# RMSNorm ahead of the projections: rows scaled on VectorE and transposed on TensorE, in place of products with a scaled diagonal

### Which function is being tuned?

```python
def rms_norm(x, g):
    xf = x.astype(jnp.float32)
    y = xf * lax.rsqrt(jnp.mean(xf * xf, axis=-1, keepdims=True) + NORM_EPS)
    return (y * g.astype(jnp.float32)).astype(x.dtype)

def reference(x, ...):
    for l in range(DEPTH):                      # 2
        h = rms_norm(x, norm_mix[l])
        z = h @ w_in[l]
        ...
        x = x + o @ w_out[l]
        h = rms_norm(x, norm_ffn[l])
        x = x + peer_ffn(h, peer_w_q[l], ...)   # starts with h @ w_q
    return rms_norm(x, norm_final)
```

### What was edited?

VectorE scales the rows of x themselves, in two halves of 512 channels for each token tile, and TensorE transposes them (four chunks wait for a half). The scaled rows lie where the squares were written. The low of weight part 1 moves from between the residual sums to between the lows of chunks 3 and 4, the lows of parts 2 and 3 move behind all chunks; that of part 0 now comes after both sums. On ScalarE the casts of parts 2 and 3 move likewise, part 2 between the chunks and part 3 behind them. SP is told at the layer's end only when TensorE's last product is done (a wait in ScalarE's program).

```diff
--- before.py
+++ after.py
@@ -232,8 +232,7 @@
         HOT = [v.bitcast(F16).rearrange("p (m n) -> p m n", m=16) for v in (ht_flat[:, 0:1024], ht_flat[:, 1024:2048], HOTX[:, :])]
         GATEH = HOTX[:, 0:128].bitcast(F16)
         DECODE = PS[:, 0:4, :].rearrange("p b n -> p (b n)").rearrange("p (m u n) -> p m u n", m=8, u=16)
-        DIAG = HOTX[:, 768:1024].rearrange("p (t n) -> p t n", t=NT)
-        SQUARES = [HN, BIG[:, 0:NT * D].rearrange("p (t d) -> p t d", t=NT)]
+        SCALED = [HN, BIG[:, 0:NT * D].rearrange("p (t d) -> p t d", t=NT)]
         FROW = BIG[:, 0:D]
         YOUT = BIG[:, D:D + NT * D].rearrange("p (t d) -> p t d", t=NT)
 
@@ -248,7 +247,7 @@
         outw_landed = sem("outw_landed")
         keys_landed = sem("keys_landed")
         sumsq_ready, rms_ready, rstd_ready, rstd_turned = sem("sumsq_ready"), sem("rms_ready"), sem("rstd_ready"), sem("rstd_turned")
-        diag_ready, h_turned, h_hi, h_lo = sem("diag_ready"), sem("h_turned"), sem("h_hi"), sem("h_lo")
+        row_ready, h_turned, h_hi, h_lo = sem("row_ready"), sem("h_turned"), sem("h_hi"), sem("h_lo")
         proj_out = sem("proj_out")
         mixed = sem("mixed")
         zeros_ready = sem("zeros_ready")
@@ -456,10 +455,10 @@
             def turn_h(k):
 
                 for t in range(NT):
-                    pe.wait_ge(diag_ready, NT * k + t + 1)
                     for c in range(DC):
-                        mm = pe.matmul(PS[:, 4 - 4 * k + c // 2, c % 2 * S + t * P:c % 2 * S + (t + 1) * P], X[:, t, c * P:(c + 1) * P], DIAG[:, t, :],
-                                       start=True, stop=True)
+                        if c % 4 == 0:
+                            pe.wait_ge(row_ready, 2 * (NT * k + t) + c // 4 + 1)
+                        mm = pe.transpose(PS[:, 4 - 4 * k + c // 2, c % 2 * S + t * P:c % 2 * S + (t + 1) * P], SCALED[k][:, t, c * P:(c + 1) * P], ident)
                         if t == NT - 1 and c % 2 == 1:
                             mm.then_inc(h_turned, 1)
 
@@ -1032,7 +1031,7 @@
             def squares(k, t, f):
 
                 a = 8 * k + 2 * t + f
-                act.activation(SQUARES[k][:, t, f * 512:(f + 1) * 512], X[:, t, f * 512:(f + 1) * 512], ACT.Square, accum_out=STAT[:, a:a + 1]).then_inc(sumsq_ready, 1)
+                act.activation(SCALED[k][:, t, f * 512:(f + 1) * 512], X[:, t, f * 512:(f + 1) * 512], ACT.Square, accum_out=STAT[:, a:a + 1]).then_inc(sumsq_ready, 1)
 
             def root(k, t):
 
@@ -1044,9 +1043,9 @@
 
                 act.activation(STAT[:, 62:63], KONST[:, 0:1], ACT.Sqrt)
 
-            def h_split(col, k):
-
-                for c in range(DC):
+            def h_split(col, k, first, last):
+
+                for c in range(first, last):
                     if c % 2 == 0:
                         act.wait_ge(h_turned, 4 * k + c // 2 + 1)
                     act.activation(HTH[:, c, :], PS[:, 4 - 4 * k + c // 2, c % 2 * S:(c % 2 + 1) * S], ACT.Identity, scale=COLS[:, col + c:col + c + 1]).then_inc(h_hi, 1)
@@ -1202,12 +1201,15 @@
                     squares(0, t, f)
                 root(0, t)
             act.wait_ge(first_landed, 32)
-            for m in range(4):
+            for m in range(2):
                 first_split(m)
             for l in range(L):
                 steps[0] = 0
                 act.wait_ge(first_landed, 32 * l + 32)
-                h_split(C_MIX, 0)
+                h_split(C_MIX, 0, 0, 4)
+                first_split(2)
+                h_split(C_MIX, 0, 4, DC)
+                first_split(3)
                 w_split_in(1)
                 act.wait_ge(go, l + 1)
                 def gates_of_decay():
@@ -1350,9 +1352,12 @@
                     root(1, t)
                     if t == 0:
                         landed(N_IN)
-                    for m in range(2 * t, 2 * t + 2):
-                        w_high(N_IN, m)
-                h_split(C_FFN, 1)
+                        for m in range(2):
+                            w_high(N_IN, m)
+                h_split(C_FFN, 1, 0, 4)
+                w_high(N_IN, 2)
+                h_split(C_FFN, 1, 4, DC)
+                w_high(N_IN, 3)
                 w_split(N_IN + 1)
                 for g in range(PH):
                     act.wait_ge(*group_done(Q_LOAD + g))
@@ -1440,10 +1445,11 @@
                         continue
                     if t == 0:
                         act.wait_ge(first_landed, 32 * l + 64)
-                    for m in range(2 * t, 2 * t + 2):
-                        act.wait_ge(v_done, 256 - 3 + m)
-                        first_split(m)
+                        for m in range(2):
+                            act.wait_ge(v_done, 256 - 3 + m)
+                            first_split(m)
                 if l < L - 1:
+                    act.wait_ge(v_done, 256)
                     act.sem_inc(arrived, 1)
 
 
@@ -1470,15 +1476,17 @@
                 dve.reciprocal(STAT[:, m + 2:m + 3], STAT[:, m:m + 1]).then_inc(rstd_turned, 1)
                 dve.wait_ge(rstd_turned, NT * k + t + 1)
 
-            def scaled_diagonal(k, t):
+            def scaled_rows(k, t):
 
                 m = 8 * k + 4 + t
                 inverse_norm(k, t)
-                dve.tensor_scalar(DIAG[:, t, :], ident, STAT[:, m + 2:m + 3], None, ALU.mult).then_inc(diag_ready, 1)
-
-            def h_lows(col, k):
-
-                for c in range(DC):
+                for f in range(2):
+                    s = slice(f * 512, (f + 1) * 512)
+                    dve.tensor_scalar(SCALED[k][:, t, s], X[:, t, s], STAT[:, m + 2:m + 3], None, ALU.mult).then_inc(row_ready, 1)
+
+            def h_lows(col, k, first, last):
+
+                for c in range(first, last):
                     dve.wait_ge(h_hi, DC * k + 2 * (c // 2) + 2)
                     dve.scalar_tensor_tensor(HTL[:, c, :], PS[:, 4 - 4 * k + c // 2, c % 2 * S:(c % 2 + 1) * S], COLS[:, col + c:col + c + 1],
                                              HTH[:, c, :].bitcast(F32), ALU.mult, ALU.subtract).then_inc(h_lo, 1)
@@ -1951,13 +1959,17 @@
 
 
             for t in range(NT):
-                scaled_diagonal(0, t)
-            w_lows(0)
+                scaled_rows(0, t)
+            w_low(0, 0)
             dve.wait_ge(rows_made, 2 * TOPK)
             for l in range(L):
                 steps[0] = 0
                 dve.wait_ge(first_landed, 32 * l + 32)
-                h_lows(C_MIX, 0)
+                h_lows(C_MIX, 0, 0, 4)
+                w_low(0, 1)
+                h_lows(C_MIX, 0, 4, DC)
+                for m in range(2, 4):
+                    w_low(0, m)
                 w_lows(1)
                 dve.wait_ge(go, l + 1)
                 for g in range(4):
@@ -2010,12 +2022,14 @@
                         dve.wait_ge(res_done, 4 + 2 * t + f)
                         xs = X[:, t, f * 512:(f + 1) * 512]
                         dve.tensor_tensor(xs, xs, PS[:, 4 + 2 * t + f, :], ALU.add).then_inc(res_out, 1)
-                        if t == 1:
-                            w_low(N_IN, f)
-                    scaled_diagonal(1, t)
+                    if t == 1:
+                        w_low(N_IN, 0)
+                    scaled_rows(1, t)
+                h_lows(C_FFN, 1, 0, 4)
+                w_low(N_IN, 1)
+                h_lows(C_FFN, 1, 4, DC)
                 for m in range(2, 4):
                     w_low(N_IN, m)
-                h_lows(C_FFN, 1)
                 for i in range(N_IN + 1, len(SPLIT)):
                     w_lows(i)
                 topk()
@@ -2056,17 +2070,15 @@
                         dve.tensor_tensor(xs, xs, PS[:, 2 * t + f, :], ALU.add).then_inc(peer_out, 1)
                         if l == L - 1:
                             final_products(t, f)
-                        elif t == 1:
-                            w_low(0, f)
                     if l == L - 1:
                         inverse_norm(0, t)
                         ys = YOUT[:, t, 512:1024]
                         dve.tensor_scalar(ys, ys, STAT[:, 6 + t:7 + t], None, ALU.mult).then_inc(y_ready, 1)
                     else:
-                        scaled_diagonal(0, t)
+                        if t == 1:
+                            w_low(0, 0)
+                        scaled_rows(0, t)
                 if l < L - 1:
-                    for m in range(2, 4):
-                        w_low(0, m)
                     dve.sem_inc(arrived, 1)
 
 
```

### What did one profiled run look like?

The page is one execution under the profiler, slowest core; times in us unless marked ns, Lnnn a source line. Parts: engine busy times, 40 slices in busy tenths (PEclk is TensorE's granted clock), DMA queues, the critical chain, the costliest instruction groups (busy, mean ns, idle before and its releaser), DMA issues.

```text
span 2031.5 us, 47094 instructions
## 1 busy us (share of the span) xinstructions
PE 2004.8 (99%) x15668; PEld 1826.5 (90%) x15668; DVE 1418.3 (70%) x3066; ACT 1334.5 (66%) x3148; POOL 391.7 (19%) x348
## 2 busy tenths in 40 slices
PE   8999999999999999999999999999999999999998
PEld 8996999999999888888899969999999998888886
DVE  6863589688887666666678534997888876666666
ACT  6740566899999555555576324669999985555554
POOL 0331066422222000000004300763222220000000
PEclk9999999999999999999999999999999999999999
DMA  6421545444444566555543124454444445555554
GB/s 237 136 83 63 168 162 173 164 165 162 165 161 159 190 208 228 199 191 188 200 150 125 65 86 163 166 186 156 164 158 163 165 166 186 193 199 186 193 199 155
DMA packets 49621, 336.75 MB, mean 166 GB/s; under 512 B 5760, under 2 KB 8448, under 8 KB 9600
## 3 DMA queue, kind: packets, MB, share of 16 engines
q1 hardware_dynamic: 49536, 335.62, 48.3%
HBM read 334.54 MB, written 1.05 MB: 165 GB/s over the span
## 4 chain that ended last, share of the span: by engine, by line
PE 95%; DVE 2%; ACT 2%; issue 0%; DMA 0%; ACTq 0%; DVEq 0%
PE ps L886 12%; PE ps L887 12%; PE ps L888 12%; PE ps L916 11%; PE ps L917 11%; PE ps L918 11%; PE ps L477 3%; PE ps L478 3%; PE ps L479 3%; PE ps L816 2%; PE ps L896 1%; PE ps L897 1%; PE ps L493 1%; PE ps L495 1%; PE ps L494 1%; PE ps L610 1%
## 5 line engine op out<-in xcount | busy, mean ns | idle before, releaser
L886 PE MATMUL ps<-h_t_hi,expert_hi 128*128 128x256 f32 x2048 | 590.7, 288 | 0.3
L887 PE MATMUL ps<-h_t_lo,expert_hi 128*128 128x256 f32 x2048 | 578.5, 282 | 0.0
L888 PE MATMUL ps<-h_t_hi,expert_lo 128*128 128x256 f32 x2048 | 578.3, 282 | 0.0
L2079 POOL TENSOR_TENSOR expert_lo<-w_ring,expert_hi 128x512 fp32r<-128x512 f32 x204 | 286.2, 1411 | 704.6 <-ACT expert_hi L1106 703.8
L886 PEld LDWEIGHTS ps<-h_t_hi,expert_hi 128*128 128x128 f32 x2048 | 391.7, 191 | 1.2 <-ACT ps L1117 0.6
L916 PE MATMUL ps<-expert_hi,act_hi 128*128 128x512 f32 x1008 | 392.2, 389 | 0.0
L917 PE MATMUL ps<-expert_lo,act_hi 128*128 128x512 f32 x1008 | 392.1, 389 | 0.0
L918 PE MATMUL ps<-expert_hi,act_lo 128*128 128x512 f32 x1008 | 392.1, 389 | 0.0
L887 PEld LDWEIGHTS ps<-h_t_lo,expert_hi 128*128 128x128 f32 x2048 | 392.0, 191 | 0.0
L888 PEld LDWEIGHTS ps<-h_t_hi,expert_lo 128*128 128x128 f32 x2048 | 391.6, 191 | 0.0
L1106 ACT CAST expert_hi<-w_ring 128x512 fp32r<-128x512 f32 x512 | 307.8, 614 | 85.5 <-PE ps L888 66.4
(11 more groups left out here) (321 smaller groups left out, 3113.3 us busy)
## 6 DMA issues: line engine op xcount, KB each, us to landing
w_ring<-u_t SPq DMA_DIRECT2D x128, 1024.0 KB, 4.9
w_ring<-v_t SPq DMA_DIRECT2D x128, 1024.0 KB, 4.9
w_ring<-w_in SPq DMA_DIRECT2D x30, 1024.0 KB, 5.0
w_ring<-w_q SPq DMA_DIRECT2D x16, 1024.0 KB, 4.9
w_ring<-w_out SPq DMA_DIRECT2D x6, 1024.0 KB, 4.9
big<-xconst SPq DMA_DIRECT2D x14, 238.0 KB, 7.4
big<-w_out SPq DMA_DIRECT2D x2, 1024.0 KB, 5.0
big<-keys SPq DMA_DIRECT2D x2, 1024.0 KB, 4.9
```

What stands on the lines that cost most here:

```text
L886: pe.matmul(o, w_hi[:, c, :], HTH[:, d, :], start=d == 0, stop=False)
L887: pe.matmul(o, w_hi[:, c, :], HTL[:, d, :], start=False, stop=False)
L888: mm = pe.matmul(o, w_lo[:, c, :], HTH[:, d, :], start=False, stop=d == DC - 1)
L2079: pool.tensor_tensor(EL[:, m % 4, :], RING[:, m // 4, (m % 4) * 512:(m % 4 + 1) * 512], EH[:, m % 4, :].bitcast(F32), ALU.subtract).then_i ...
```

### How long did it take before?

| what | value |
|---|---|
| time, median of 3 runs (lowest to highest) | 2032.61 us (2032.51 to 2033.39) |
| the profiled execution: its time, its span | 2033.31 us, 2031.5 us |
| granted TensorE clock, mean | 0.999 |
| TensorE busy (PE) | 2004.8 us, 99% |
| VectorE busy (DVE) | 1418.3 us, 70% |
| ScalarE busy (ACT) | 1334.5 us, 66% |
| TensorE's share of the chain that ended last | 95% |
| transposes elsewhere in the kernel (line 562), 12 of them: matmul, weight load, median | 272 ns, 140 ns |
| products with DIAG (line 461), 128 records for 64 products: matmul, weight load, median | 275 ns, 192 ns |

### Did it help?

Change in run time: +0.52%.

| | before | changed |
|---|---|---|
| median of 6 interleaved runs | 2033.23 us (2032.51 to 2033.81) | 2041.89 us (2037.74 to 2052.49) |
| ratio, 95% interval | 1 | 1.0052 (1.0039 to 1.0065) |
| profiled execution: time, span | 2033.31 us, 2031.5 us | 2038.28 us, 2036.5 us |
| mean granted TensorE clock, profiled | 0.999 | 0.997 |

The change costs 8.7 us (2041.89 - 2033.23), where the prediction's sum had 1.6 us. The runs are also no longer alike: before they lie within 1.3 us, after within 15 us. The longest runs have the lowest clock: 0.997 and 0.995 at 2038.28 and 2037.74 us, 0.994 at 2042.20, 0.991 at 2049.34, 0.989 at 2052.49.

The account below looks back on a forecast made before the run. TensorE was taken as the bound, busy for 99% of the span. Losing 2.4 us at three norms and gaining 0.8 us at the start summed to +1.6 us, 2034.2 us; 2034.0 us was held likeliest, range 2030.5 to 2036.0 us.

Parts of the forecast that it names:

- the prediction's sum: Whole kernel: +2.4 us at three norms inside the run and -0.8 us at the start, +1.6 us, giving 2034.2 us.
- 0.8 us gained at the start: First norm: ScalarE begins 1.6 us earlier, of which the interleaved lows take 0.8 back, so -0.8 us.
- 0.8 us lost at each of the three norms inside the run: Later norms: lows of weight parts, among and behind the chunks' lows, delay TensorE; about 0.8 us each, +2.4 us.
- the shorter turn: Head of each norm: transposes take about half of the products' 2.05 us, but only some 0.3 us is on the path.
- the turn of tile 1 starts: Head of each norm: VectorE writes two 128x512 pieces instead of one diagonal, so the last token tile turns some 0.2 us later.
- ScalarE starts: Head of each norm: ScalarE starts on the first pair of chunks, so quicker transposes save only some 0.3 us on the path.
- At the start of the run ScalarE began: First norm: two casts instead of four and quicker transposes let ScalarE begin near 11.1 us instead of 12.69, 1.6 us earlier.
- the w_low taken from between the residual sums: Head of each norm: its removal saves about 0.6 us, but two longer scalings ahead of the sums leave nothing.
- The rival that was named: Each norm: shorter turn worth its whole 1 us, interleaved lows hidden, 2028.5 us; chance 0.05 for faster.
- The step that failed: Whole kernel: the change acts only through four short TensorE stops, one at each norm's head; no size for anything else.

### Why was the prediction wrong?

The forecast was 2034.0 us (2030.5 to 2036.0), a change within 0.2% as likeliest: 0.8 us gained at the start, 0.8 us lost at each of the three norms inside the run, 1.6 us in sum. The kernel took 2041.89 us against 2033.23, a ratio of 1.0052.

**The main cause: the change makes TensorE's program shorter, and TensorE, which is the bound, loses its clock and stands.** With TensorE kept at work by a second turning of tile 0 at the norms inside the run, the changed kernel took 2034.9 us at a clock of 0.999, which is 1.6 us over before and inside the range. The other 7 us were in no term of the sum. They have two parts, and the filling removes both at once: it holds the clock and moves the code.

**The clock at the norms, about 2 us.** The forecast counted the shorter turn (1.09 us for 2.05) as a gain or as nothing. But TensorE does less between two waits: at the norm between the layers 2.35 us of standing, 1.09 us of transposes, 1.03 us of standing. Its granted clock then goes to 1.2 GHz, and its products start 0.21 us apart instead of 0.12 for some 3.4 us. With plain products of 2.05 us in the place of the transposes, and the later rows and interleaved lows kept, the clock was 0.999 in ten of ten runs. So the shorter turn is the cause, by its work and by the longer waits that it leaves, which were not told apart. It is not the place of the code: with 64 idle instructions in front the clock fell all the same. The price is read from the kernel whose program was moved by 64 places: no stand, clock falling at the norms, 2038.77 us, less up to 2.0 us of later start, so 2036.8 us or a little more. That is some 1.9 us over the 2034.9 us of the kernel with the clock held; by the residual sums it is 1.5 us. All of this 1.5 us lies at the one norm where its clock was low for 6.8 us; at the other two, with 3.4 us, it lost nothing. The changed kernel's two traces lost 0 to 0.9 us at each fall of 3.4 us and 1.7 us at the one of 6.8. That a short fall is this cheap fits VectorE's lows, 0.4 us a chunk, which pace these products anyway; no run shows it apart. The Trainium skill (TensorE: Matmul & The Clock Gate, Part 1: The HAM clock gate) has activity releasing the throttle and names waits as what brings it back. The traces agree in the main; but in one of them the same waits, 1.99 and 0.89 us at the first layer's second norm, left the clock at 1.00. The same page (Part 4: PE-mode transpose) says that transposes do not count as busy in the same way. Here they did: with sixteen transposes as filling the clock was 0.998 or 0.999 in ten of eleven runs, and 1.00 at all three norms in the eleventh.

**A stand in the second layer's mixers, about 5 us of the median.** In the changed kernel TensorE stands 1.5 to 2.0 us amid 48 small products, with no semaphore to wait for, just after a 1 MB load of weights has filled the DMA engines. It then may run at 1.2 GHz for 17 us: that stretch cost 10.7 us in one execution (2047.08 us) and 3.5 us in another (2038.28 us). Seven of the 16 runs of the changed kernel are above 2047 us; the longest, up to 2052.49 us, have no trace. The stand comes from where the instructions lie. Transposes leave fewer instructions than float32 products (64 matmul and 64 weight-load records fewer in the whole run, 96 in all by the second layer's mixers), so all later ones move up. With 64 idle instructions in front of TensorE's program the stand was gone and two of twelve runs were long, though the clock still fell at the norms; at 256 places from the changed kernel it was back, ahead of the same product, though the clock at the norms held. The size is what remains: 2042.0 us (median of the 16 runs) less 2036.8 us. That it is the loading of instructions, kept waiting by the weight load, is argued and fits the traces. In the four traces with the stand, successive packets of one instruction queue land 7.4 to 8.1 us apart there (4.1 to 4.7 us in the kernel before, in the one with the filling by products and in the one moved by 64 places). The late packet lands as the weight load ends, at 1154.4 us in the changed kernel, and TensorE goes on 2.2 to 2.4 us behind it each time, at 1156.86 us there. Whose instructions the packet holds, the traces do not say. The Trainium skill (Runtime: NRT & Kernel Launch, Instruction fetch mechanics) has each engine fetch its code in blocks of 256 instructions and calls the cost mostly hidden. That the stand is back at 256 places, and not at 64, agrees with such blocks, as one case. The cost does not agree: 1.2 to 2.0 us here, and 9.0 us in the trace in which the clock fell behind it (by the stretch, over the kernel with the clock held and less the norm's own loss).

**What held.** The sum itself was right in its kind. With the clock held the norms inside the run lost 0.8, 0.8 and 0.7 us, where 0.8 each was said. The terms inside a norm hold too: at the norm between the layers the turn of tile 1 starts 0.24 us later after the first residual sum (0.2 said), and ScalarE starts 0.28 us sooner behind the turn's start (0.3 said). At the start of the run ScalarE began 1.3 to 1.7 us earlier, as said, but the first stretch gained only 0.0 to 0.5 us in three traces, not 0.8; that 2034.9 us meets the sum to 0.1 us is therefore in part luck. That the w_low taken from between the residual sums gives nothing back was right as well: the second sum ends where it did, since two scalings of 0.4 us stand ahead of it.

**The rival that was named** had the interleaved lows hidden and 1 us gained at each norm, 2028.5 us. It fell: the reorder alone, with the scaled diagonal kept, cost 3.3 us (2036.6 us, clock 0.999), 0.7 to 1.1 us a norm. Without the reorder, rows and transposes alone took 2042.2 us, so the order is not what took the kernel out of the range.

**The step that failed** is the one that the change acts only through four short stops of TensorE at the heads of the norms. It left TensorE's rate and everything behind the norms at nothing, without a reason. In its place the runs showed products 0.21 instead of 0.12 us apart behind the norms (about 2 us), and a stand of 1.5 to 2.0 us in the mixers 130 us behind the norm, with up to 17 us at 1.2 GHz after it (about 5 us of the median). There were rows for a doubt: TensorE's wait of 1.20 us ahead of the turn, a turn of 2.05 us that would halve, and the start of the run, where 16 products took 5.89 us instead of 4.1 (two turns of 2.05). The granted clock reads 1.00 there, so these last rows tell that the rate can change, and not why.

**What stays open.** Why the clock falls behind the stand in some runs and not in others; the kernel before has such long runs too, 5 of 67 above 2039 us, and so had two of twelve with 64 instructions in front and one of eleven with the filling by transposes. The trace of this last one has no stand. So long runs do not need the stand; they are only far more frequent with it. And that the stand is an instruction load was not seen directly, only placed by the moves. The kernel that had the stand without the norms' clock falling started 21 us late; its stretch with the stand took 1.3 us more, but a time of the whole kernel free of that start was not measured.

### What carries over to other kernels?

Where TensorE is the bound, a cheaper operation between two of its waits isn't free: look at the granted clock of the stretch, and if it falls, give TensorE something harmless to do in the wait. Here 2 us of repeated work at each of three norms brought the kernel from 2041.9 to 2034.9 us, though the larger part of that, some 5 us, came from moving the code. When runs of a kernel begin to differ by several microseconds, compare the clock of each and look for waits marked "issue", and move the program by some instructions before a cause is given to what was edited.

### What did the hardware show that was not expected?

- Transposes keep the clock at 2.4 GHz as well as products: 2034.94 us with sixteen transposes as filling (0.998 or 0.999 in ten of eleven runs), 2034.90 us with eight float32 products (0.999 in ten of ten).
- 64 instructions that only count up a semaphore, ahead of all work, took a stand of 1.5 to 2.0 us (9.0 us with the clock behind it in one trace) out of the run, 1150 us later.
- 192 such instructions delayed TensorE's first product from 8.34 to 30.26 us, 64 of them to 10.72 us. The price per instruction is not constant.
- A fall of the clock for 3.4 us behind a norm cost 0 to 0.9 us, one of 6.8 us cost 1.5 to 1.7 us.
- A float32 product of 128x128 by 128x128 shows two matmul and two weight-load records (128 for 64 products), a transpose of the same size one of each, and a turn of eight chunks takes 2.05 and 1.09 us.
